# Keeping eight merge slabs in bf16 from SBUF instead of casting them in DRAM during the second scan

## Chip, cores and metric

The kernel runs on the 8 cores of one Trainium2 chip, each core with its own sequence of the prompt batch and its sixteenth of the sample group. The metric is the device time in microseconds of the slowest core.

## What is computed

One layer of a hybrid decoder. Every token block goes through a normalised input projection, three branches (causal pooling, a Mamba-2 scan, cross-attention into 256 memory tokens), and a gated merge:

```python
h = _rmsnorm(x, norm_w)
proj = jnp.einsum('bld,de->ble', h, w_in)
...
y_ssm, h_new = _ssd_scan(xs, dt, A, Bm, Cm, h0)
...
merged = (gates[:, :, 0] * (y_pool @ w_pool_out)
          + gates[:, :, 1] * (y_ssd @ w_ssd_out)
          + gates[:, :, 2] * (y_att @ w_att_out))
x_out = x + merged @ w_out
```

A prompt sequence has 2048 tokens; 128 sample sequences of 8 tokens, with their own states and memory caches, are computed beside it. All inputs are f32.

## The kernel before

The prompt is worked in four blocks t = 0 to 3 of 512 tokens. Each block has three stages: a **seam** (`pe_seam`: the first eight convolutions of the block, and the output projection `pe_out` of the block before), a **scan** of sixteen slots s = 0 to 15 (`pe_slot`, g, j = divmod(s, 4)), and a **merge** (`pe_merge`: gates and branch projections in the order of the list `MERGE`). The text calls them scan one and merge one (t = 0), scan two (t = 1), and so on. Between the matmuls of merge one lie small pieces of the sample group (`pe_place`, `act_place`, `dve_place`, `pool_place`): its convolution, its chunk and its pooling. They read blocks that earlier stages have left in DRAM (`s_xin<-spx`, `s_pxB<-stpx`, `s_zp<-spx`), fetched by the SP queue in the order of `sp_merge`.

The programs of PE, ACT, DVE, POOL and SP are written out by hand; each engine works its own list in order and stands at every semaphore wait until it is met.

**Weights.** They are cut into slabs of 128 x 4096. In DRAM (`wcat`) a slab is f32, 2 MB; in SBUF it is bf16, 1 MB. There are four slab buffers (`NSLAB`, tiles slab_71 to slab_74 in the listings), used in turn over `slab_list`. All slab loads are issued from POOL by `load_slabs` (L378), which casts on the way; the load of slab n waits until PE has done slab n - 4. `next_slab(key)` (L405) asks for all slabs up to four behind the named one.

Sixteen slabs belong to the merge: G00, G02, P00, P02, G01, P01a, P01b, G10 (here called the first eight, rows 0 to 7) and P10, G12, P12, G11, P11a, P11b, O0, O1 (the last eight, rows 8 to 15). O0 and O1 are the output projection, used in the seam behind the merge. The merges of t = 1 to 3 read all sixteen from a bf16 copy in DRAM, `wb`. That copy is made by `cast_slab` (L397), a DMA from `wcat` to `wb`, issued by POOL in `pool_slot` (L1686): rows 8 to 15 in the even slots of scan one, rows 0 to 7 in scan two. A cast waits for the cast two before it. So merge one reads its first eight slabs from `wcat` and its last eight from `wb`.

What lies around these instructions on POOL: in `pool_merge` (L1909) `next_slab` stands between the sample pieces; after its last two calls, for P11a and P11b, comes `pool_seam` (L1399), which begins with `pool_chead` (L696), the copy of three history columns ahead of each convolution. `act_tap3` (L703) waits for that copy before its third instruction, `chist`, which frees the PSUM bank of the convolution; PE has three such banks in its ring (`MMR`). The seam ends with four more `next_slab` calls and then `pool_hsd` and `pool_xdd` of slot 0 of the scan, for which PE waits in `pe_chunk`.

```python
            if n >= NSLAB:
                e.wait_ge(*filled(*slab_end.get(slab_list[n - NSLAB][0], ())))
```

Of the kernel before, what the change touches and what calls it, by code (L numbers as in the profile page):

```python
# [15 lines left out]
NSLAB = 4  # L16
SLABS = ["BC0", "X0", "ZS0", "QU0", "X1", "AP0", "BC1", "ZS1", "QU1", "X2", "AP1", "ZS2", "QU2", "X3", "AP2", "ZS3", "QU3", "AP3",
         "G00", "G02", "P00", "P02", "G01", "P01a", "P01b", "G10", "P10", "G12", "P12", "G11", "P11a", "P11b", "O0", "O1"]
# [6 lines left out]
class Board:  # L25
# [21 lines left out]
    def mark(self, name, *key, by=1):  # L47
        self.count[name] = self.count.get(name, 0) + by
        self.value[(name,) + key] = self.count[name]
        return self.sem(name), by  # L50

    def at(self, name, *key):
        return self.sem(name), self.value.get((name,) + key, 0)
# [17 lines left out]
    def filled(self, *key):  # L71
        b, n, _ = self.bank.get(key, (0, 0, 0))
        return self.sem("bank%d_full" % b), n
# [117 lines left out]
def build():  # L191
# [3 lines left out]
    mark, at, claim, full, filled, free, freed = bd.mark, bd.at, bd.claim, bd.full, bd.filled, bd.free, bd.freed  # L195
# [22 lines left out]
    wb_d = TT(nc.dram_tensor("wb", [16 * 128, 4096], BF16, kind="Internal"), 4096)  # L218
# [36 lines left out]
    slabs = sb.ring("slab", 4096, BF16, NSLAB)  # L255
# [94 lines left out]
    slab_list, slab_no, slab_end = [], {}, {}  # L350
# [24 lines left out]
                slab(("O%d" % cb, t), 4 + SLABS.index("O%d" % cb))  # L375
    loaded = [0]

    def load_slabs(e, upto):  # L378

        while loaded[0] <= min(upto, len(slab_list) - 1):  # L380
            n = loaded[0]
            key, index = slab_list[n]
            if n >= NSLAB:
                e.wait_ge(*filled(*slab_end.get(slab_list[n - NSLAB][0], ())))
            if key[0] in ("K", "V"):
                e.dma(slabs[n % NSLAB].a(0), (ck_d if key[0] == "K" else cv_d).a(index * 128 * 4096, [1, 4096])).then_inc(
                    *mark("slab%d_in" % (n % NSLAB), *key, by=16))
            else:
                src, row = wcat_d, index
                row_ = SLABS.index(key[0]) - 18 if key[0] != "M" else -1  # L390
                if row_ >= 0 and (key[1] or row_ >= 8):
                    src, row = wb_d, row_
                    e.wait_ge(*at("wb%d_out" % (row % 2), row))
                e.dma(slabs[n % NSLAB].a(0), src.a(row * 128 * 4096, [1, 4096])).then_inc(*mark("slab%d_in" % (n % NSLAB), *key, by=16))
            loaded[0] = n + 1

    def cast_slab(e, row):  # L397

        order = list(range(8, 16)) + list(range(8))
        n = order.index(row)  # L400
        if n >= 2:
            e.wait_ge(*at("wb%d_out" % (order[n - 2] % 2), order[n - 2]))
        e.dma(wb_d.a(row * 128 * 4096, [1, 4096]), wcat_d.a((22 + row) * 128 * 4096, [1, 4096])).then_inc(*mark("wb%d_out" % (row % 2), row, by=16))

    def next_slab(e, *key):  # L405

        load_slabs(e, slab_no[key] + NSLAB)

    def slab_at(key):
        return at("slab%d_in" % (slab_no[key] % NSLAB), *key)  # L410
# [5 lines left out]
    def pool_setup(e):  # L416
# [5 lines left out]
        def nxt():  # L422
            n[0] += 1
            return mark("const", n[0])

        load_slabs(e, 0)
        e.dma(dtw.a(0, [32, 8], [1, 32]), bass.AP(w_dt_d.h, 0, [[32, 128], [128 * 32, 8], [1, 32]])).then_inc(*mark("dtw_in", by=16))
        e.memset(ident_f.a(0), 0.0).then_inc(*nxt())
# [33 lines left out]
        e.wait_ge(*at("xt1_in", 0, 1))  # L462
        e.wait_ge(*at("xr1_in", 0, 3))
        load_slabs(e, NSLAB - 1)
        for j in range(4):
            pool_root(e, 0, j)
# [229 lines left out]
    def pool_chead(e, t, n):  # L696
        e.wait_ge(*at("taps", *conv_prev(t, n, 3)))
        if t:
            e.wait_ge(*at("msum", t - 1, 1, 1, 3))
        e.wait_ge(*(freed("x", t - 1, n) if t else at("const", "ident")))  # L700
        e.cp(cext[n % 3].a(0, [1, 3]), chist.a(CONV[n] * 3, [1, 3])).then_inc(*mark("chead", t, n))
# [232 lines left out]
    def pool_xdd(e, t, s):  # L934
        g, j = divmod(s, 4)
        e.wait_ge(*freed("cum", t))
        e.wait_ge(*freed("xT", t, s))
        e.wait_ge(*filled("st", *prev_s(t, s, 2)))
        e.tt(xdd[s % 2].a(0, [64, 8], [1, 64]), xdt[s % 2].a(0, [64, 8], [1, 64]), ecd.a(128 + j * 32 + g * 8, [1, 8], [0, 64]),
             ALU.mult).then_inc(*mark("xdd", t, s))  # L940

    def pool_hsd(e, t, s):

        g, j = divmod(s, 4)
        h = hst.a(g * 512, [64, 8], [1, 64])
        e.wait_ge(*freed("cum", t))
        e.wait_ge(*(at("hstb", *((t, s - 1) if j else (t - 1, g * 4 + 3))) if t or j else at("const", "all")))
        e.tt(h, h, ecd.a(256 + j * 32 + g * 8, [1, 8], [0, 64]), ALU.mult).then_inc(*mark("hsd", t, s))
# [143 lines left out]
    def pool_window(e, t, b8):  # L1092
        w = (2, 4, 8, 16)[b8 // 2]
        prev = (t, b8 - 2) if b8 >= 2 else (t - 1, b8 + 6)
        px = pext[b8 % 2]
        e.wait_ge(*at("dT", *prev))
        prev_rows(e, t)
        e.wait_ge(*(at("phist", t - 1, b8) if t else at("const", "ident")))
        e.cp(px.a(0, [1, 15]), phist.a(b8 * 15, [1, 15])).then_inc(*mark("phead", t, b8))
        e.wait_ge(*at("phead", t, b8))  # L1100
        e.wait_ge(*freed("u", t, b8))
        e.cp(phist.a(b8 * 15, [1, 15]), px.a(512, [1, 15])).then_inc(*mark("phist", t, b8))

        e.wait_ge(*at("dT", *((t, b8 - 1) if b8 else (t - 1, 7))))
        e.tt(ta.a(1, [1, 526]), px.a(1, [1, 526]), px.a(0, [1, 526]), ALU.add).then_inc(*mark("win", t, b8, 2))
        if w >= 4:
            e.wait_ge(*at("win", t, b8, 2))
            e.tt(tb.a(3, [1, 524]), ta.a(3, [1, 524]), ta.a(1, [1, 524]), ALU.add).then_inc(*mark("win", t, b8, 4))
        if w >= 8:
            e.wait_ge(*at("win", t, b8, 4))  # L1110
            e.tt(ta.a(7, [1, 520]), tb.a(7, [1, 520]), tb.a(3, [1, 520]), ALU.add).then_inc(*mark("win", t, b8, 8))
        if w >= 16:
            e.wait_ge(*at("win", t, b8, 8))
            e.tt(tb.a(15, [1, 512]), ta.a(15, [1, 512]), ta.a(7, [1, 512]), ALU.add).then_inc(*mark("win", t, b8, 16))
# [152 lines left out]
    def conv_group(g):  # L1267

        return [range(8, 12), range(16, 20), range(20, 24), ()][g]
# [411 lines left out]
    def pool_cache(e, t, g, pos):  # L1681
        if t >= 2:
            for m in cache_units(g, pos):
                next_slab(e, "KV"[t - 2], m)

    def pool_slot(e, t, g, j):  # L1686
        s = g * 4 + j
        if j < 3:
            pool_xdd(e, t, s + 1)
        if s < 15:  # L1690
            pool_hsd(e, t, s + 1)
        if t == 0 and s % 2 == 0:
            cast_slab(e, 8 + s // 2)
        if t == 1 and s < 12 and s % 3 < 2:
            cast_slab(e, s // 3 * 2 + s % 3)
        if j == 0:
            for n in conv_group(g)[:3]:
                pool_chead(e, t, n)
        elif j == 1:
            next_slab(e, "QU%d" % g, t)  # L1700
            pool_cache(e, t, g, 0)
            pool_cache(e, t, g, 1)
            pool_window(e, t, g * 2)
        elif j == 2:
            pool_cache(e, t, g, 2)
            if g < 3:
                pool_chead(e, t, conv_group(g)[3])
            pool_window(e, t, g * 2 + 1)
            if g == 0:
                pool_chead(e, t, 12)  # L1710
                pool_chead(e, t, 13)
            if g < 3:
                next_slab(e, "X%d" % (g + 1), t)
        else:
            if g == 0:
                pool_chead(e, t, 14)
                pool_chead(e, t, 15)
            if g < 3:
                pool_xdd(e, t, s + 1)
            next_slab(e, "AP%d" % g, t)  # L1720
            if g == 0:
                next_slab(e, "BC1", t)
            if g < 3:
                next_slab(e, "ZS%d" % (g + 1), t)
# [1536 lines left out]
    def pool_program(e):  # L3261
        loaded[0] = 0
        pool_setup(e)
        for t in range(4):
            pool_seam(e, t)
            for g in range(4):
                for j in range(4):
                    pool_slot(e, t, g, j)
            pool_merge(e, t)
        pool_seam(e, 4)  # L3270
        pool_tail(e)
# [171 lines left out]
```

## Time and profile before

| | us |
|---|---|
| median of 3 runs | 1717.35 (1716.17 to 1721.34) |
| the profiled execution | 1724.75 |
| its span on the slowest core, core 3 | 1723.2 |
| spans of the eight cores | 1688.5 to 1723.2 |
| PE, DVE, ACT, POOL busy on core 3 | 1376.9, 1013.7, 796.7, 548.6 |
| DMA queue of POOL (q0), share of the 16 DMA engines | 55.3% |
| DMA queue of SP (q1), share of the 16 DMA engines | 15.9% |

The trace is of one execution. Its own time is 1.5 us more than its span and 7.4 us more than the median of the runs. Busy shares are averages over the stages; what a wait costs is read in its stage, from the chain that ended last and from the gap before the matmul that was waiting. "To landing" is the time from a DMA's issue to its semaphore. Windows and times are microseconds from the start of the span.

### The profile page before, as it was taken

To read this page: it belongs to the slowest core of one execution; us is meant where nothing else is said; L and a number is where in the kernel's file an instruction comes from. 1 tells how busy PE (TensorE), PEld (TensorE's weight loads), DVE (VectorE), ACT (ScalarE), POOL (GpSimd) and SP (SyncE) were. 2 spreads that over 40 slices of the span, in tenths; PEclk is the share of its full clock that TensorE was granted. 3 is DMA by queue.
4 is the path that set the end of the run, shared out by engine and by line. 5 is a ranking of instruction groups with operands and counts; after the bars stand their busy time and mean duration, and the time that the engine had idled before them with its cause. 6 is when DMAs were issued, how large, how long until landed. Compare 5 with 4: busy or idle time off the path is not lost.

```text
span 1723.2 us, 29994 instructions; the slowest of 8 cores (1688.5 to 1723.2 us)
## 1 busy us (share of the span) xinstructions
PE 1376.9 (80%) x9074; PEld 707.2 (41%) x9074; DVE 1013.7 (59%) x1611; ACT 796.7 (46%) x1570; POOL 548.6 (32%) x759
## 2 busy tenths in 40 slices
PE   2888989777787888867887868689898778799994
PEld 1444545333333444423344334344343334355543
DVE  3566776463477678635377756654367675764343
ACT  2666665242256566522356555452245565452221
POOL 4123344211424144534223222343313222343201
PEclk9999999988899999989899989899999999899998
DMA  9798988864489799387748676837859558728654
GB/s 183 132 173 142 157 143 147 162 187 138 125 189 143 118 141 157 137 268 261 228 109 152 107 131 107 172 97 216 280 146 185 103 95 151 129 103 272 224 170 173
DMA packets 74006, 278.00 MB, mean 161 GB/s; under 512 B 13930, under 2 KB 21226, under 8 KB 52586
## 3 DMA queue, kind: packets, MB, share of 16 engines
q0 software_dynamic: 26752, 187.51, 55.3%
q1 hardware_dynamic: 47098, 88.57, 15.9%
q8 instruction: 78, 1.28, 0.3%
q14 instruction: 78, 0.64, 0.1%
HBM read 360.76 MB, written 54.43 MB: 241 GB/s over the span
## 4 chain that ended last, share of the span: by engine, by line
PE 42%; DMA 30%; DVE 9%; issue 8%; ACT 5%; POOL 2%; SPq 2%; DVEq 1%; ACTq 0%; POOLq 0%
PE psb L106 36%; DMA slab<-wcat 15%; DMA ssm_s<-s_h0n 5%; PE psb L105 4%; DMA s_xin<-spx 2%; PE psb L109 2%; DMA s_h0n<-sts 2%; DVE cacc L134 2%; SPq L156 2%; DMA nw_bc<-nw 1%; DMA xt<-xp 1%; DMA slab<-wb 1%; DMA s_cdg<-scd 1%; DVE xn L134 1%; ACT E L121 1%
## 5 line engine op out<-in xcount | busy, mean ns | idle before, releaser
L106 PE MATMUL psb<-hT,slab 128*128 128x512 bf16 x2560 | 618.9, 393 | 62.4 <-DVE gtmp L134 20.4
L106 PEld LDWEIGHTS psb<-hT,slab 128*128 128x128 bf16 x2560 | 251.6, 101 | 360.3 <-issue 111.5
L134 DVE SCALAR_TENSOR_TENSOR cacc<-cext,cwT,cacc 128x512 f32<-128x512 f32 x288 | 238.4, 835 | 25.2 <-ACT cext L121 4.3
L124 POOL TENSOR_TENSOR xdd<-xdt,ecd 128x512 bf16<-128x512 bf16 x64 | 70.0, 1094 | 384.1 <-DVE xdt L124 248.6
L106 PE MATMUL psb<-slab,hT 128*128 128x512 bf16 x512 | 129.6, 403 | 43.8 <-DMA slab<-wcat 33.2
L134 DVE SCALAR_TENSOR_TENSOR MT<-E,CBm 128x512 bf16<-128x512 f32 x128 | 99.5, 789 | 81.4 <-ACT E L121 81.0
L121 ACT ACTIVATE gt<-psb 128x512 f32<-128x512 f32 x96 | 56.5, 596 | 164.0 <-PE psb L106 164.0
L106 PE MATMUL psb<-ysT,slab 128*128 128x512 bf16 x512 | 116.0, 384 | 0.1
L124 DVE TENSOR_TENSOR s_h0n<-s_h0n,psb 128x512 f32<-128x512 f32 x64 | 43.4, 685 | 118.5 <-POOL s_h0n L124 74.7
L121 ACT ACTIVATE cacc<-psb,cbT,cwT 128x512 f32<-128x512 f32 x96 | 74.8, 779 | 82.6 <-PE psb L106 76.7
L124 POOL TENSOR_TENSOR s_h0n<-s_h0n,s_cdg 128x512 f32<-128x512 f32 x64 | 69.1, 1084 | 90.5 <-ACT s_h0b L121 90.1
L106 PEld LDWEIGHTS psb<-slab,hT 128*128 128x128 bf16 x512 | 50.0, 102 | 114.5 <-issue 70.2
L121 ACT ACTIVATE s_h0b<-s_h0n 128x512 bf16<-128x512 f32 x64 | 39.3, 627 | 113.6 <-DMA s_h0n<-sts 90.2
L156 POOL DMA_DIRECT2D slab<-wb x62 | 35.4, 572 | 154.0 <-PE psb L106 98.1
L124 POOL TENSOR_TENSOR st<-st,mhalf 128x1 f32<-128x1 f32 x36 | 31.7, 882 | 164.5 <-DVE st L131 164.4
L121 ACT ACTIVATE szs<-psb 128x512 f32<-128x512 f32 x64 | 38.3, 598 | 95.6 <-PE psb L106 95.5
L124 POOL TENSOR_TENSOR hst<-hst,ecd 128x512 f32<-128x512 f32 x64 | 70.1, 1096 | 36.5 <-ACT hst_b L121 25.5
L106 PE MATMUL psb<-SelR,lhsE 128*128 128x512 bf16 (+1 forms) x136 | 51.7, 387 | 37.4 <-ACT E L121 22.4
L121 ACT ACTIVATE E<-psb 128x512 f32<-128x512 f32 x128 | 76.0, 606 | 5.2 <-PE psb L106 3.1
L156 POOL DMA_DIRECT2D slab<-wcat x84 | 47.1, 564 | 87.9 <-PE psb L106 68.5
L121 ACT ACTIVATE hst_b<-hst 128x512 bf16<-128x512 f32 x64 | 40.4, 632 | 75.0 <-DVE hst L124 75.0
L106 PEld LDWEIGHTS psb<-ysT,slab 128*128 128x128 bf16 x512 | 49.8, 99 | 58.3 <-issue 3.1
(312 smaller groups left out, 2532.3 us busy)
## 6 DMA issues: line engine op xcount, KB each, us to landing
slab<-wcat POOLq DMA_DIRECT2D x84, 1024.0 KB, 15.2
slab<-wb POOLq DMA_DIRECT2D x62, 1024.0 KB, 7.3
wb<-wcat POOLq DMA_DIRECT2D x16, 1024.0 KB, 16.8
s_h0n<-sts SPq DMA_DIRECT2D x64, 256.0 KB, 6.1
ssm_s<-s_h0n SPq DMA_DIRECT2D x64, 256.0 KB, 6.8
xt<-xp SPq DMA_DIRECT2D x22, 512.0 KB, 8.0
slab<-ck POOLq DMA_DIRECT2D x8, 1024.0 KB, 14.0
slab<-cv POOLq DMA_DIRECT2D x8, 1024.0 KB, 12.6
```

The costliest lines, as they stand in the source:

```text
L105: return self.e.matmul(out, lhsT=lhsT, rhs=rhs, start=start, stop=stop, skip_group_check=True)
L106: return self.e.matmul(out, lhsT=lhsT, rhs=rhs, start=start, stop=stop)
L109: return Dry() if self.e is None else self.e.transpose(out, in_, ident)
L121: return self.e.activation(out=out, in_=in_, func=func, **kw)
L124: return Dry() if self.e is None else self.e.tensor_tensor(out=out, in0=in0, in1=in1, op=op)
L134: return Dry() if self.e is None else self.e.scalar_tensor_tensor(out=out, in0=in0, scalar=scalar, in1=in1, op0=op0, op1=op1)
L156: return Dry() if self.e is None else self.e.dma_start(out=out, in_=in_)
```

## The change

`cast_slab` now makes rows 0 to 7, in the even slots of scan one; scan two has none. Merge one reads rows 0 to 7 from `wb`, and rows 8 to 15 from `wcat`. These last eight are written to `wb` from the slab buffer by a new function, `keep_slab`: after the load of slab n, slab n - 3 is written out if it is one of them. `load_slabs` waits before it overwrites such a slab until PE is done with it and its write has landed.

```diff
+    def wb_row(key):
+        return SLABS.index(key[0]) - 18 if key[0] in SLABS else -1
+
+    def keep_slab(e, n):
+
+        key = slab_list[n][0]
+        row = wb_row(key)
+        if row >= 8 and key[1] == 0:
+            e.wait_ge(*slab_at(key))
+            e.wait_ge(*at("wb%d_out" % (row % 2), row - 2))
+            e.dma(wb_d.a(row * 128 * 4096, [1, 4096]), slabs[n % NSLAB].a(0)).then_inc(*mark("wb%d_out" % (row % 2), row, by=16))
...
             if n >= NSLAB:
-                e.wait_ge(*filled(*slab_end.get(slab_list[n - NSLAB][0], ())))
+                old = slab_list[n - NSLAB][0]
+                e.wait_ge(*filled(*slab_end.get(old, ())))
+                if wb_row(old) >= 8 and old[1] == 0:
+                    e.wait_ge(*at("wb%d_out" % (wb_row(old) % 2), wb_row(old)))
...
-                if row_ >= 0 and (key[1] or row_ >= 8):
+                row_ = wb_row(key)
+                if row_ >= 0 and (key[1] or row_ < 8):
...
+            if n >= 3:
+                keep_slab(e, n - 3)
...
         if t == 0 and s % 2 == 0:
-            cast_slab(e, 8 + s // 2)
-        if t == 1 and s < 12 and s % 3 < 2:
-            cast_slab(e, s // 3 * 2 + s % 3)
+            cast_slab(e, s // 2)
```

POOL, end of merge one and start of the seam of t = 1, before. `slab_72` receives O0; `slab_73` first holds P11a and then receives O1; `slab_74` first holds P11b and then receives X0. The `cext` copies are the convolution heads.

```order
L156 DMA slab_72<-wb 128x4096
L124 TENSOR_TENSOR st_64<-st_64,mhalf_49 128x1 x2
L156 DMA slab_73<-wb 128x4096
L156 DMA slab_74<-wcat 128x4096
L137 COPY cext_97<-chist_69 128x3
L137 COPY cext_98<-chist_69 128x3
```

The same place after the change:

```order
L156 DMA slab_72<-wcat 128x4096
L156 DMA wb<-slab_73 128x4096
L124 TENSOR_TENSOR st_64<-st_64,mhalf_49 128x1 x2
L156 DMA slab_73<-wcat 128x4096
L156 DMA wb<-slab_74 128x4096
L156 DMA slab_74<-wcat 128x4096
L137 COPY cext_97<-chist_69 128x3
L137 COPY cext_98<-chist_69 128x3
```

O0 and O1 now come from `wcat`, each is followed by the write of an earlier buffer, and the load of X0, with the `cext` copies behind it, waits for the second of these writes.

POOL, end of the seam of t = 1 and slot 0 of scan two, after the change. `slab_72` holds O0 and `slab_73` O1 until PE is done with them; the loads are QU0, X1, AP0 and BC1; `hst` and `xdd` are `pool_hsd` and `pool_xdd`.

```order
L156 DMA slab_72<-wcat 128x4096
L156 DMA wb<-slab_73 128x4096
L156 DMA slab_73<-wcat 128x4096
L156 DMA slab_74<-wcat 128x4096
L156 DMA slab_71<-wcat 128x4096
L124 TENSOR_TENSOR hst_77<-hst_77,ecd_126 128x512
L124 TENSOR_TENSOR xdd_111<-xdt_109,ecd_126 128x512
L124 TENSOR_TENSOR xdd_112<-xdt_110,ecd_126 128x512
L124 TENSOR_TENSOR hst_77<-hst_77,ecd_126 128x512
L137 COPY cext_99<-chist_69 128x3
```

Before, the second row was not there, and `L156 DMA wb<-wcat 32x16384` stood ahead of the last one.

## Rows read from the trace of the kernel before

**Rows 1.** Busy time by stretch, core 3: merge one; then seam and scan two.

```profile
313.00:469.40 156.40, 111.72 (x577) 52.50 (x578) 73.87 (x165) 46.75 (x85) 41.26 (x70) 0.87 0.58 153
476.20:720.50 244.30, 205.80 (x1234) 101.31 (x1231) 180.82 (x265) 145.76 (x293) 90.97 (x121) 0.95 0.81 140
```

**Rows 2.** The chain that ended last: start, length, what.

```profile
313.41 23.70 DMA s_xin<-spx
338.96 18.02 DMA s_xin<-spx
...
427.08 5.34 DMA s_pxB<-stpx
...
445.06 7.43 DMA s_zp<-spx
...
541.03 21.11 DMA slab<-wcat
```

**Rows 3.** Timeline of ACT: start, length, instruction, idle before it and releaser.

```profile
337.19 1.65 ACT L121 ACTIVATE s_cacc<-s_xin,cbT,cwT 128x128 f32<-128x128 f32 x4 [8.47 <-DMA s_xin<-spx]
...
357.06 1.65 ACT L121 ACTIVATE s_cacc<-s_xin,cbT,cwT 128x128 f32<-128x128 f32 x4 [8.63 <-DMA s_xin<-spx]
...
474.28 0.17 ACT L121 ACTIVATE chist<-psb 128x3 f32<-128x3 f32 x1
```

**Rows 4.** DMA queues in 311:331, then 331:361: packets, MB, share of 16 engines.

```profile
q0 software_dynamic: 254, 1.95, 61.7%
q1 hardware_dynamic: 366, 1.41, 24.2%
...
q0 software_dynamic: 338, 2.38, 46.6%
q1 hardware_dynamic: 1538, 3.57, 41.7%
```

**Rows 5.** Slab loads: f32 alone (443.35), two f32 (326.56), bf16 alone (368.78), two bf16 (379.52).

```profile
DMA to landing us min/median/max: 9.0/9.0/9.0
...
DMA to landing us min/median/max: 14.3/17.8/21.4
...
DMA to landing us min/median/max: 5.2/5.2/5.2
...
DMA to landing us min/median/max: 6.2/7.2/8.2
```

**Rows 6.** Timeline of PE at four waits.

```profile
359.33 5.82 PE L106 MATMUL psb<-hT,slab 128*128 128x512 bf16 x16 [10.63 <-ACT rb L121]
...
480.02 1.89 PE L106 MATMUL psb<-slab,mT 128*128 128x512 bf16 x8 [1.93 <-DMA slab<-wb]
...
507.53 8.57 PE L106 MATMUL psb<-slab,hT 128*128 128x512 bf16 x32 [4.90 <-DMA slab<-wcat]
...
562.28 3.32 PE L106 MATMUL psb<-slab,hT 128*128 128x512 bf16 x8 [5.39 <-DMA slab<-wcat]
```

**Rows 7.** Timeline of POOL: O0, O1, X0, convolution heads, QU0 to AP0, first xdd.

```profile
458.23 0.57 POOL L156 DMA_DIRECT2D slab<-wb  x1
...
468.18 0.57 POOL L156 DMA_DIRECT2D slab<-wb  x1 [8.28 <-PE psb L106]
468.75 0.55 POOL L156 DMA_DIRECT2D slab<-wcat  x1
469.82 0.44 POOL L137 COPY cext<-chist 128x3 f32<-128x3 f32 x3 [0.53 <-DVE mT L124]
...
503.92 1.63 POOL L156 DMA_DIRECT2D slab<-wcat  x3
...
520.76 1.35 POOL L124 TENSOR_TENSOR xdd<-xdt,ecd 128x512 bf16<-128x512 bf16 x1 [2.52 <-DVE xdt L124]
```

**Rows 8.** Landing of the loads issued at 468.18 and 468.75, least and most.

```profile
DMA to landing us min/median/max: 11.7/14.6/17.4
```

**Rows 9.** A store of 1 MB from SBUF to DRAM, by the DMA issues.

```profile
ssm_p<-hfin SPq DMA_DIRECT2D x1, 1024.0 KB, 7.1
```

More of the change, by code:

```diff
@@ L389, in load_slabs @@
                 src, row = wcat_d, index
-                row_ = SLABS.index(key[0]) - 18 if key[0] != "M" else -1
-                if row_ >= 0 and (key[1] or row_ >= 8):
+                row_ = wb_row(key)
+                if row_ >= 0 and (key[1] or row_ < 8):
                     src, row = wb_d, row_
@@ L394, in load_slabs @@
                 e.dma(slabs[n % NSLAB].a(0), src.a(row * 128 * 4096, [1, 4096])).then_inc(*mark("slab%d_in" % (n % NSLAB), *key, by=16))
+            if n >= 3:
+                keep_slab(e, n - 3)
             loaded[0] = n + 1
     def cast_slab(e, row):
[L399 to L402, printed above, removed]
+        if row >= 2:
+            e.wait_ge(*at("wb%d_out" % (row % 2), row - 2))
         e.dma(wb_d.a(row * 128 * 4096, [1, 4096]), wcat_d.a((22 + row) * 128 * 4096, [1, 4096])).then_inc(*mark("wb%d_out" % (row % 2), row, by=16))
```

## The prediction

> **What bounds the kernel now.** I read the spans of the cores, the busy time by stage, the chain that ended last, and then the timelines of PE, POOL and ACT where that chain leaves PE. Core 3 sets the time. In merge one PE is busy for 112 of 156 us, in seam and scan two for 206 of 244 [rows 1]. So the change, which touches only these two stretches, meets 45 us of PE idle time in the one and 38 us in the other, and can be worth something in both, with either sign.
>
> In merge one the chain hangs twice on transfers of the sample group, for 23.7 and 18.0 us [rows 2]. They are 256 KB each. ACT stands 8.5 and then 8.6 us for them, and behind the second lies `rb`, for which PE has been idle 10.6 us [rows 3, 6]. These transfers are slow because the DMA engines are full: in 311 to 361 POOL's queue takes 61.7% of 20 us and 46.6% of 30 us, together 26.3 us, and SP's 24.2% and 41.7%, together 17.4 us [rows 4]. Later in the merge the chain hangs on s_pxB (5.3 us) and s_zp (7.4 us) [rows 2]. In the seam PE waits 1.9 us for O1 and 4.9 us for ZS0; in scan two 5.4 us for ZS1 [rows 6], whose load took 21.1 us [rows 2] behind two casts.
>
> **The change, part by part.** My durations are these. An f32 slab alone lands after 9.0 us; of two f32 loads issued 0.5 us apart the second lands 7.1 us behind the first, so a queued one costs 7.6 us of the queue. A bf16 slab alone takes 5.2 us and a queued one 2.5 us (8.2 - 6.2 + 0.5) [rows 5]. No row shows a 1 MB write on POOL's queue. I bound it by the queued bf16 load, 2.5 us, and by the 1 MB store of `hfin`, 7.1 us to landing [rows 9]. I take 3 us behind a load that is still running, nearer to the first, because the queue is then already moving and both move the same bytes of bf16.
>
> *(a) First half of merge one: gain.* Of the first eight slabs the four loaded from 311 on, P02, G01, P01a and P01b, become bf16: 4 x (7.6 - 2.5) = 20 us less work for DMA engines that had 43.7 us of it. G10 and the earlier ones only relieve what follows. With s_xin there in time ACT could start the first sample convolution at 328.7 (337.2 - 8.5) instead of 337.2 [rows 3]. The transfer behind it is then bound by SP's own 17.4 us and four bf16 loads of 2.5 us, 27 us from 311.6, so about 340 instead of 357. The most that can come back ahead of `rb` is 8.5 + 8.6 = 17.1 us. The least is 8, if SP's queue itself is the bound for the second. I take **-15**.
>
> *(b) Second half of merge one: cost.* P10 to P11b are read as f32 and each is written out. Each of these loads comes 15 to 30 us ahead of its use, so 4 us more per load hide behind the projections. Two things are not free. P11b's load must wait for G12's write, which stands behind P11a's load, 9 + 3 us; POOL's next piece, though, waits for s_pxB until 427.1 + 5.3 = 432.4 [rows 2], which covers some 5 us of delay. But s_pxB now meets an f32 load and a write on the engines where there was nothing, and the two s_yd stores ahead of it and s_zp meet writes. Between 1 and 9 us; I take **+5**, nearly the price of one and a half writes, for three meetings.
>
> *(c) POOL's wait at the seam: cost, and the largest.* Before, POOL issued O1 at 468.2 and X0 at 468.8 and copied the heads at 469.8 [rows 7]. X0's buffer held P11b, which now must be written first, behind O1's load. P11a's write lands about 3 us after O0's f32 load (458.2 + 9.0), so at about 470 to 471, where O1's load starts; P11b's write follows. Before, one bf16 and one f32 load issued at 468.2 landed within 18 us, because SP fetches the block's residual rows at that time [rows 8]. One f32 load and one write are the same work with the order reversed, so P11b's write lands at about 487. Until then POOL stands, and behind it the head copies; ACT stands at the first `chist` (474.3 before [rows 3]), now at 488. PE can do two convolutions and then has no bank, so `pe_out` begins at about 488 instead of 476.2. O1 has landed by then, so its 1.9 us vanish [rows 6]. X0, issued at 487, lands at 497, before its use at about 504. That gives 12.3 - 1.9, and 0.6 for the DVE work that had been done meanwhile: **+11**. At least +3 (O1 and the write at their unloaded 9 + 3 us, 480), at most +16 (a write of 7 us).
>
> *(d) POOL's wait at the end of the seam: cost.* ZS0's wait of 4.9 us stays, as its load moves with PE. Behind it O0's write must land before QU0 is loaded, then O1's write, behind QU0, before X1 and AP0. QU0 goes out at about 522 instead of 504 + 11 = 515; O1's write lands 9 + 3 us later or a little more, at about 536. POOL then issues X1, AP0 and BC1 and comes to `xdd` at about 540, where it would have been at 520.8 + 11 + 1.3 = 533 to 534 at the end of it [rows 7]. PE waits for that `xdd` in slot 0. **+5.5**; between 0 and 8. QU0, X1 and AP0 themselves still land before their use.
>
> *(e) Scan two without casts: gain.* ZS1's load, issued at 541.0, lands at 550 instead of 562; PE was ready for it at 556.9 (562.28 - 5.39). The 5.4 us go; the eight matmuls behind it ran 3.32 us instead of 1.89 [rows 6], which is 1.4 us more; and POOL's cast issues, about as long as the 0.57 us of a slab load [rows 7], stood twice ahead of a head copy for which ACT waited. **-8**; between -5.4 and -11.
>
> Scan one keeps its eight casts in the same slots, with other rows, and merges two to four are as before: nothing. PE, DVE and ACT have the same instructions.
>
> Sum: -15 + 5 + 11 + 5.5 - 8 = **-1.5 us**. The profiled execution would become 1724.75 - 1.5 = 1723.3. It lies 7.4 us over the median of the runs, so the median becomes 1717.35 - 1.5, **1716**.
>
> *A rule against it.* A load alone and a queued one differ by 1.4 us in f32 and by 2.7 us in bf16 [rows 5]; that is what these rows show as the fixed part of a transfer, and most of it is already in the landing of the load ahead of each write. The Trainium skill, "DMA: Bandwidth & Descriptors", section "Anatomy of one DMA — SWDGE (gpsimd) path", gives about 2 us fixed, most of it until a write is confirmed and heaviest for HBM, plus bytes over 436 GB/s: by that, an estimate, 4.4 us for each of these writes, where I have 3. POOL waits for three of them in (c) and (d), so by the page the sum would be about +2.7 instead of -1.5.
>
> **The rivals.**
>
> *Short wait at the seam (faster).* If the round of O1 and P11b's write is done at about 480, because SP's loads finish ahead of it, (c) is +3 and the sum -9.5: **1708**. For it: the DMA engines are at 0.81 over the stretch [rows 1] and a write does not read HBM. Against it: the 17.4 us of X0's load [rows 8].
>
> *The write-backs hold POOL (slower).* Place: the end of merge one and of the seam. If a write lands 7 us after the load ahead of it, as `hfin` suggests [rows 9], (c) becomes +16, (d) +8 and (b) +9, while (a) and (e) stay: +10, **1727**. It decides the sign from the point where (c) and (d) together exceed 18 us; I have 16.5.
>
> *The first half keeps its wait (slower).* If the sample transfers are slow because SP's queue holds 17.4 us of its own work, (a) is below its range at -6 and the sum is +7.5: **1725**. Against it: POOL's queue had 61.7% of the engines in the first 20 us and SP's only 24.2% [rows 4].
>
> That the change doesn't do what it says is excluded by the listing of instructions: eight writes from slab buffers, no cast in scan two.
>
> **How the numbers follow.** A measurement of this kernel can tell about 0.3%, 5 us, from no change. Forecast, -5 to +5 around 1716: 0.35. Short wait: 0.34. Write-backs hold POOL: 0.20. First half keeps its wait: 0.11. So faster 0.34, same 0.35, slower 0.31. All five terms at their low ends give -17.1 + 1 + 3 + 0 - 11 = -24, at their high ends -8 + 9 + 16 + 8 - 5.4 = +20; that they all lie at one end is unlikely. The range, **1701 to 1732**, is 5 to 7 us past the outer cases, 1708 and 1727.
>
> **What would show it.** In the new trace: PE's gap ahead of `rb` gone or under 2 us, and merge one's first half shorter by some 15 us; the first `cext` copy of the seam about 15 to 20 us behind O1's issue instead of 1.6; the first matmul of `pe_out` late by 11 us relative to the end of the merge; QU0 and X1 no longer issued together but 12 to 14 us apart; no wait for ZS1. The prediction is wrong if the head copies follow O1's issue within 8 us, if s_xin still takes over 15 us twice, or if a PE wait for a slab of the last eight appears in merge one.

## The result and the profile after

The change makes the kernel slower: 1730.27 us median (1726.65 to 1733.57) against 1721.34 (1716.17 to 1724.45), in five runs each, a ratio of 1.006 with a 95% interval of 1.0033 to 1.0087. I had forecast no change, 1716 (-1.5 us), with a range of 1701 to 1732. The measured time lies inside that range, but the kernel is slower by more than the spread of the runs, and the two largest costs came out well above my terms.

To see where, I cut the program at five points of PE's timeline: the first matmul on `ypool` (merge one), the first on `ysT`, the first on `dtw` (seam), the first on ZS0, and the first on `ypool` again (merge two). The lengths between them, each the median over the eight cores of one profiled execution, in us:

| | scan one and before | merge one to `ysT` | `ysT` to seam | seam to ZS0 | scan two |
|---|---|---|---|---|---|
| before, two executions | 311.7, 310.1 | 51.4, 50.8 | 104.1, 102.6 | 34.4, 35.4 | 214.6, 215.1 |
| after, two executions | 310.8, 311.6 | 38.3, 40.2 | 116.2, 115.2 | 53.2, 53.4 | 214.0, 213.5 |
| difference of the means | +0.3 | -11.8 | +12.3 | +18.4 | -1.1 |

The second row of each kernel comes from two runs that only repeat them (in the experiments). The difference over the last four stages is +17.8 us; the measured ratio says 6 to 15.

The slowest core is now core 5, where [rows 6] shows core 3; lines of core 5 before the change stand below. PE's timeline after the change (start, length, instruction, idle before it and releaser):

```profile
337.21 3.61 PE L106 MATMUL psb<-hT,slab 128*128 128x512 bf16 x16 [1.63 <-DVE gtmp L134]
...
347.46 5.98 PE L106 MATMUL psb<-hT,slab 128*128 128x512 bf16 x16 [6.63 <-ACT rb L121]
...
433.44 3.57 PE L106 MATMUL psb<-hT,slab 128*128 128x512 bf16 x8 [21.54 <-DVE gtmp L134]
...
471.42 0.95 PE L106 MATMUL psb<-dtw,hT 128*128 128x32 bf16 x32 [1.15 <-ACT hT L121]
...
492.73 1.99 PE L106 MATMUL psb<-tri_p,nav 128*96 128x128 f32 x8 [11.75 <-ACT chist L121]
494.51 4.18 PE L106 MATMUL psb<-slab,mT 128*128 128x512 bf16 x16
...
523.46 8.48 PE L106 MATMUL psb<-slab,hT 128*128 128x512 bf16 x32 [4.05 <-DMA slab<-wcat]
```

The same core before the change, the first half of merge one and its longest wait in the second half:

```profile
343.92 6.44 PE L106 MATMUL psb<-hT,slab 128*128 128x512 bf16 x16 [9.24 <-DVE gtmp L134]
...
359.37 5.55 PE L106 MATMUL psb<-hT,slab 128*128 128x512 bf16 x16 [9.01 <-ACT rb L121]
...
434.51 3.57 PE L106 MATMUL psb<-hT,slab 128*128 128x512 bf16 x8 [12.78 <-DVE gtmp L134]
```

The matmuls behind `rb` start at 347.5 instead of 359.4. The gap in the second half of the merge grows from 12.8 to 21.5 us, and in the seam a new one of 11.75 us appears, for `chist`. The wait for O1 is gone, the one for ZS0 has stayed, and ZS1's [rows 6] is gone. The chain that ended last, in the same stretch (start, length, what):

```profile
332.15 12.95 DMA s_xin<-spx
...
389.32 5.54 DMA syd<-s_yd
396.58 11.80 DMA syd<-s_yd
409.19 3.85 DMA syd<-s_yd
413.84 9.82 DMA syd<-s_yd
425.82 5.14 DMA s_pxB<-stpx
438.27 5.73 DMA s_zp<-spx
444.86 9.05 DMA s_zp<-spx
460.21 13.69 DMA wb<-slab
475.00 16.06 DMA wb<-slab
```

Against [rows 2]: of the two s_xin waits one is left, with 13 us. Four stores of `s_yd`, one behind the other, now carry the chain for 31.0 us. On the same core before the change two of them did, for 8.2 us, and what followed took as long as it does now:

```profile
414.70 5.89 DMA syd<-s_yd
421.40 2.31 DMA syd<-s_yd
425.88 6.14 DMA s_pxB<-stpx
439.34 4.46 DMA s_zp<-spx
444.65 8.94 DMA s_zp<-spx
```

At the seam the chain now passes through the write-backs of P11a and P11b. POOL's timeline shows how it stands there:

```profile
409.77 0.59 POOL L156 DMA_DIRECT2D slab<-wcat  x1 [12.40 <-DMA wb<-slab]
...
459.65 0.57 POOL L156 DMA_DIRECT2D slab<-wcat  x1
460.21 0.54 POOL L156 DMA_DIRECT2D wb<-slab  x1
474.43 0.57 POOL L156 DMA_DIRECT2D slab<-wcat  x1 [12.58 <-DMA wb<-slab]
475.00 0.54 POOL L156 DMA_DIRECT2D wb<-slab  x1
491.60 0.53 POOL L156 DMA_DIRECT2D slab<-wcat  x1 [16.06 <-DMA wb<-slab]
492.12 0.43 POOL L137 COPY cext<-chist 128x3 f32<-128x3 f32 x3
...
527.58 0.57 POOL L156 DMA_DIRECT2D slab<-wcat  x1 [6.82 <-DMA wb<-slab]
528.15 0.54 POOL L156 DMA_DIRECT2D wb<-slab  x1
```

In [rows 7] the first head copy followed O1's issue by 1.6 us; here by 17.7 (474.43 to 492.12). For the load of O1 and the write of P11b, issued 0.57 us apart, the landings, least and most, are:

```profile
DMA to landing us min/median/max: 13.3/14.7/16.1
```

And ACT stands at its first `chist` for that copy:

```profile
492.41 0.17 ACT L121 ACTIVATE chist<-psb 128x3 f32<-128x3 f32 x1 [13.24 <-POOL cext L137]
```

### The profile page after: what moved, and what is told of

It is laid out like the page before. It is cut to its first block, busy times and chain, and to the rows that moved or that the text cites. A ratio compares the mean times of both kernels' runs of the same rounds, so it can differ in the third digit from the quotient of the medians.

```text
span 1727.0 us, 30002 instructions; the slowest of 8 cores (1703.8 to 1727.0 us)
## 1 busy us (share of the span) xinstructions
PE 1382.9 (80%) x9074; PEld 711.5 (41%) x9074; DVE 1013.6 (59%) x1611; ACT 796.7 (46%) x1570; POOL 549.7 (32%) x759
## 4 chain that ended last, share of the span: by engine, by line
PE 44%; DMA 25%; DVE 10%; issue 9%; ACT 6%; POOL 3%; SPq 1%; DVEq 1%; ACTq 0%; POOLq 0%
PE psb L106 38%; DMA slab<-wcat 10%; PE psb L105 4%; DMA ssm_s<-s_h0n 3%; DMA wb<-slab 3%; DVE cacc L134 2%; PE psb L109 2%; DMA s_h0n<-sts 2%; DMA syd<-s_yd 2%; DMA nw_bc<-nw 1%; DMA xt<-xp 1%; ACT E L121 1%; DMA s_zp<-spx 1%; ACT p L121 1%; DVE xn L134 1%
## 5 line engine op out<-in xcount | busy, mean ns | idle before, releaser
L134 DVE SCALAR_TENSOR_TENSOR cacc<-cext,cwT,cacc 128x512 f32<-128x512 f32 x288 | 238.8, 836 | 38.5 <-POOL cext L137 13.2
L121 ACT ACTIVATE s_h0b<-s_h0n 128x512 bf16<-128x512 f32 x64 | 39.2, 627 | 114.1 <-DMA s_h0n<-sts 78.2
L156 POOL DMA_DIRECT2D slab<-wcat x84 | 47.3, 566 | 122.3 <-DMA wb<-slab 60.6
L156 POOL DMA_DIRECT2D slab<-wb x62 | 35.4, 572 | 158.5 <-PE psb L106 90.6
L121 ACT ACTIVATE szs<-psb 128x512 f32<-128x512 f32 x64 | 38.2, 597 | 88.0 <-PE psb L106 87.9
L121 ACT ACTIVATE hst_b<-hst 128x512 bf16<-128x512 f32 x64 | 40.6, 634 | 72.7 <-DVE hst L124 72.7
## 6 DMA issues: line engine op xcount, KB each, us to landing
slab<-wcat POOLq DMA_DIRECT2D x84, 1024.0 KB, 12.4
```

Source lines behind the costliest of these rows:

```text
L121: return self.e.activation(out=out, in_=in_, func=func, **kw)
L134: return Dry() if self.e is None else self.e.scalar_tensor_tensor(out=out, in0=in0, scalar=scalar, in1=in1, op0=op0, op1=op1)
L156: return Dry() if self.e is None else self.e.dma_start(out=out, in_=in_)
```

## The experiments

All cut at the same landmarks, medians over the cores of one profiled execution. The two executions of each kernel above differ by up to 2 us in a stage. Ratios are to the kernel before, on the same chip.

| | to `ysT` | to seam | to ZS0 | scan two | ratio (95%) |
|---|---|---|---|---|---|
| before, mean of two | 51.1 | 103.4 | 34.9 | 214.9 | |
| after, mean of two | 39.3 | 115.7 | 53.3 | 213.8 | 1.006 (1.0033 to 1.0087) |
| e1_swap | 37.8 | 108.0 | 41.3 | 213.4 | 0.9953 (0.9924 to 0.9982) |
| e2_keep_n2 | 38.4 | 118.1 | 44.8 | 206.9 | 0.9999 (0.9973 to 1.0025) |
| e3_cast16 | 53.1 | 103.9 | 35.8 | 205.5 | 1.0131 (1.0079 to 1.0183) |
| e4_keep4 | 37.4 | 114.9 | 43.4 | 212.2 | 0.9991 (0.9959 to 1.0023) |
| e5_yd2 | 37.4 | 114.1 | 51.9 | 214.6 | 1.0059 (1.0041 to 1.0078) |
| e6_late | 38.0 | 107.7 | 41.0 | 206.7 | 0.9928 (0.9906 to 0.995) |
| e7_mix | 38.2 | 104.2 | 34.8 | 206.9 | 0.9854 (0.9817 to 0.989) |
| e8_double | 38.0 | 122.2 | 59.8 | 221.7 | |
| e9_mix_yd2 | 38.0 | 101.9 | 35.3 | 206.2 | 0.9868 (0.9825 to 0.9911) |

My theory after the trace: the write-backs cost, in the second half by meeting the sample's stores on the DMA engines, in the seam by holding POOL. The rivals: the f32 loads cost by themselves; and, in the second half, POOL's own waits.

**The swap without write-backs (e1_swap).** The last eight slabs are cast in DRAM in scan two. `KEEP` is empty, `CAST` is rows 8 to 15.

```diff
-        if row >= 8 and key[1] == 0:
+        if row in KEEP and key[1] == 0:
...
+        if t == 1 and s < 12 and s % 3 < 2 and s // 3 * 2 + s % 3 < len(CAST):
+            cast_slab(e, CAST[s // 3 * 2 + s % 3])
```

> The change without its write-backs: the first eight slabs are cast in scan one and read as bf16, the last eight are read as f32 in merge one and cast in DRAM in scan two, so only the order of the rows is swapped. Stage lengths as medians over cores (before / after: first half of merge one 51.4 / 38.3, second half 104.1 / 116.2, seam to the first matmul on ZS0 34.4 / 53.2, scan two 214.6 / 214.0). If the write-backs cost the second half and the seam: 38, 106, 37, 215, in all 9 to 12 us under before, about 1709. If the f32 loads alone cost the second half, because the sample's small stores meet them: 38, 113 or more, 37, 215, about 2 to 5 us under before. If POOL's wait is not what delays the seam but the f32 loads of O0 and O1, the seam stays over 45.

Measured: 37.8, 108.0, 41.3, 213.4 and 0.9953. The first-half gain is there in full, and the second half costs 4.6 us instead of 12.3. So the f32 loads pay for a good third of the second half and the write-backs for the rest. In the seam the f32 loads alone cost 6.4 of the 18.4 us (the cores lie between 36.0 and 44.3), which neither of my first two expectations had. More than half of it stands in PE's timeline of this kernel, in the row of O1:

```profile
465.62 3.33 PE L106 MATMUL psb<-slab,mT 128*128 128x512 bf16 x8 [4.17 <-DMA slab<-wcat]
```

O1 in f32, issued together with X0, lands after 14.6 us; PE waits 4.2 instead of 1.9, and the eight matmuls behind the wait take 3.33 us instead of 1.89 [rows 6], together 3.7 us. The rest was not traced.

**Each write-back one slab earlier (e2_keep_n2).**

```diff
-            if n >= 3:
-                keep_slab(e, n - 3)
+            if n >= 2:
+                keep_slab(e, n - 2)
```

> The change with each write-back issued one slab earlier (slab n - 2 behind the load of slab n), so that the buffer's next load waits less; the bytes are the same. If the seam is late because POOL stands behind P11b's write: the first head copy follows O1's issue within 2 us, the seam falls from 53 to about 38 to 42, and the time from 1730 to about 1716 to 1720. If it is the load on the DMA engines, the seam stays at 50 or more. The second half of merge one keeps its 116 us (within 3) if it is the bytes that cost there, and falls under 110 if it is POOL's waits.

Measured: the seam falls by 8.5 us to 44.8, scan two by 6.9 to 206.9, and the time is that of the kernel before. The seam is above the 38 to 42 that I expected, and its cores differ widely, from 40.6 to 50.8. On the slowest core POOL now waits 2.4 us there and not 16.1:

```profile
470.15 0.57 POOL L156 DMA_DIRECT2D slab<-wcat  x1 [8.31 <-PE psb L106]
473.16 0.53 POOL L156 DMA_DIRECT2D slab<-wcat  x1 [2.44 <-DMA wb<-slab]
473.68 0.54 POOL L156 DMA_DIRECT2D wb<-slab  x1
474.21 0.43 POOL L137 COPY cext<-chist 128x3 f32<-128x3 f32 x3
```

The first head copy follows O1's issue by 4.1 us, where I expected 2. The bytes are the same, so in the median 8.5 us of the seam and 6.9 of scan two are POOL's waits and not traffic. The second half stays at 118.1, although the load that had waited 12.4 us for a write there (409.77 above) now waits for none:

```profile
406.08 0.59 POOL L156 DMA_DIRECT2D slab<-wcat  x1 [8.45 <-PE psb L106]
```

So there it is the bytes, not POOL's waits.

**All sixteen casts in scan one (e3_cast16).**

```diff
-        if t == 0 and s % 2 == 0:
-            cast_slab(e, s // 2)
+        if t == 0:
+            cast_slab(e, s)
```

Merge one reads only from `wb`, and `keep_slab` does nothing.

> No write-backs and no casts in scan two: all sixteen slabs are cast in scan one, one in each slot, and merge one reads only bf16. It measures the first-half gain and the scan-two gain of my sum without the two costs. If they were sized right: first half 38, second half 104, seam 34 to 36, scan two 207 (8 less). Scan one pays for eight more casts: its DMA engines are 0.89 busy, eight more of about 7 us are 56 us of queue, so between 5 and 35 us more; in all between 1700 and 1730. If scan two does not shorten by more than 2 us, the casts there cost nothing and term (e) was wrong.

Measured: scan two 205.5, 9.4 less, so term (e) stands, and second half and seam are as before. Scan one pays 33 us (344.7 against 311), and the time, 1.3% over the kernel before, is above the 1700 to 1730 that I expected. The other miss is the first half, 53.1 instead of 38, though every load in it is bf16. On POOL the last casts go out right ahead of the merge:

```profile
334.66 0.56 POOL L156 DMA_DIRECT2D wb<-wcat  x1
342.64 0.53 POOL L156 DMA_DIRECT2D wb<-wcat  x1 [0.50 <-DMA wb<-wcat]
```

The s_xin transfer issued at 348.1 then hangs for 31.6 us in the chain. So bf16 loads alone do not give the gain of (a): here they are all bf16 and the casts still in POOL's queue take the gain back. What counts is how much work that queue holds when the sample's transfers start.

**Write-backs for four slabs only (e4_keep4).** As e1_swap with KEEP = (8, 9, 10, 11), and the other four cast in scan two.

> Write-backs only for P10, G12, P12 and G11; P11a, P11b, O0 and O1 are cast in DRAM in the first slots of scan two. If the second half pays for writes that meet the sample's stores: it stays at 112 to 117, the seam falls to about 37, the time is about 1719 to 1723. If the second half pays for the f32 loads: it is the same as in the swap without write-backs, within 2 us.

Measured: 114.9 against 108.0 of the swap: four writes cost the second half 6.9 us. The seam is 43.4, not 37; O0 and O1 are read as f32 here as in e1_swap, where it was 41.3.

**A second s_yd buffer (e5_yd2).**

```diff
-        if g:
-            e.wait_ge(*at("yd_out", g - 1))
+        if g >= 2:
+            e.wait_ge(*at("yd%d_out" % (g % 2), g - 2))
...
-        e.act(sm.yd.a(0), pf[bd.of(*key)].a(0), AF.Copy).then_inc(*free(*key))
+        e.act(sm.yd[g % 2].a(0), pf[bd.of(*key)].a(0), AF.Copy).then_inc(*free(*key))
```

> The change with a second s_yd buffer, so that ACT needn't wait for the store of the group before; all transfers are as in the change. If the second half of merge one is 12 us longer because the four s_yd stores (3.8, 11.8, 3.9 and 9.8 us to landing, one behind the other) meet loads and write-backs on the DMA engines: it falls from 116 to between 104 and 110 and the time by 5 to 10 us. If POOL's waits for the write-backs or the slabs' own lateness cost there: it stays within 2 us of 116. The seam stays at 53 in both.

Measured: 114.1 against 115.7, and 1.0059: my theory of the single buffer falls. The chain of this kernel shows why:

```profile
395.66 11.81 DMA syd<-s_yd
408.27 5.09 DMA syd<-s_yd
415.88 10.72 DMA s_pxB<-stpx
433.90 6.76 DMA s_zp<-spx
```

The stores overlap in part, but SP issues s_u and s_pxB only when all of them have landed (`sp_sL_first`), and s_pxB then meets the same traffic, 10.7 us instead of 5.1.

**Casts of scan two from slot 3 on (e6_late).** As e1_swap, with `if t == 1 and s in (3, 4, 6, 7, 9, 10, 12, 13)`.

> The swap without write-backs, but the eight casts of scan two begin in slot 3 instead of slot 0. If the casts cost in scan two only because the first two stand ahead of ZS1's load: scan two is 206 to 208 instead of 213.4, as without any cast (205.5), and the time is about 6 us under the swap. If each cast costs alike through its traffic: scan two stays at 211 or more.

Measured: scan two 206.7 against 213.4, ratio 0.9928. Eight casts are there and cost nothing more than none (205.5): only the first two, ahead of ZS1's load, did. In e1_swap PE waits for ZS1 on all eight cores, 4.3 to 9.5 us; in e6_late on none.

**Other rows first (e7_mix).**

```diff
+    FIRST_CAST, THEN_CAST = [3, 4, 5, 6, 13, 12, 15, 14], [0, 1, 2, 7, 8, 9, 10, 11]
+    THEN_SLOTS = [3, 4, 6, 7, 9, 10, 12, 13]
...
-                if row_ >= 0 and (key[1] or row_ < 8):
+                if row_ >= 0 and (key[1] or row_ in FIRST_CAST):
...
-            cast_slab(e, s // 2)
+            cast_slab(e, FIRST_CAST[s // 2])
+        if t == 1 and s in THEN_SLOTS:
+            cast_slab(e, THEN_CAST[THEN_SLOTS.index(s)])
```

No write-backs; a cast waits for the last one on its own semaphore.

> No write-backs; scan one casts P02, G01, P01a, P01b, P11b, P11a, O1 and O0, scan two, from slot 3 on, the other eight. Merge one then has f32 loads only where nothing waits: ahead of it and in its middle. If the first-half gain comes from P02 to P01b being bf16: 38 to 40 there. Second half 104 to 107, because G11 to P11b no longer meet the s_yd stores in f32. Seam 34 to 36 against 41.3 of the swap, if O0 and O1 in f32 cost the 7 us there. Scan two 207. In all about 18 to 22 us under before, 1698 to 1702. If G10 and the first three slabs in f32 take the gain back, the first half is over 44.

Measured: 38.2, 104.2, 34.8, 206.9 and 0.9854, about 25 us under the kernel before and the best of all. Each stage length is where it was expected. The time is 25 us less rather than 18 to 22, of which the four stages account for 20. Against e6_late only the choice of rows differs, and it gives 3.5 us in the second half (P11a and P11b no longer f32) and 6.2 in the seam (O0 and O1).

**Every write-back twice (e8_double).** In `keep_slab` the same `e.dma` once more, to a second tensor. One profile, no timed comparison.

> The change with every write-back issued twice, the second time to another place in DRAM: twice the write bytes, and POOL waits for the second. If a write costs the queue 2.5 to 3 us as I took: the seam grows from 53 by about 6 (two writes in its chain), scan two by about 3. The second half grows by 3 to 12 us if writes that meet the sample's stores are what costs there, and by under 2 if it is the f32 loads.

Measured: second half +6.5, seam +6.5, scan two +7.9, where I had expected 3. Two doubled writes lie in the seam's chain and two ahead of `xdd`, so one more queued write costs POOL 3.3 to 4.0 us. On POOL the load of X0 shows it:

```profile
499.88 0.53 POOL L156 DMA_DIRECT2D slab<-wcat  x1 [19.84 <-DMA wb<-slab]
```

It is 19.8 us instead of 16.1.

**The mixed order with two s_yd buffers (e9_mix_yd2).** The edits of e7_mix and e5_yd2 together.

> The mixed order of casts with the second s_yd buffer. Where the s_yd stores no longer meet f32 loads and write-backs, a second buffer can take away only ACT's wait for a store of 2 to 6 us: the second half falls from 104 by 0 to 3 us and the time is that of the mixed order or up to 3 us less, 1695 to 1699.

Measured: 101.9 in the second half, 2.3 less, but 0.9868 in time, within the interval of e7_mix.

**Both kernels once more (c1_before, c2_after).**

> The kernel before once more, for its stage lengths. In the first trace the stages behind merge two, which the change doesn't touch, are together 8 to 9 us longer than in the change. If that is only this execution: they come out at 824 us (median over cores, from the seam of t = 2 on) instead of 832, and the first stages stay at 51.4, 104.1, 34.4, 214.6 within 2 us each. If the change really shortens them, they stay at 830 or more.

> The change once more, for its stage lengths: 38.3, 116.2, 53.2, 214.0 within 2 us each if they are a property of the kernel; from the seam of t = 2 on 824 us.

Measured: the first stages repeat within 2 us. From the seam of t = 2 on, before gives 834.8 and 824.3 us, after 824.1 and 834.4. Those stages vary by 10 us from one execution to the next, and no effect of the change is seen in them.

## Why the prediction was wrong, step by step

**(a) First half, -15 (-8 to -17): right within its range, -11.8.** On core 5 PE's wait behind the first s_xin transfer fell from 9.2 to 1.6 us; the one ahead of `rb` fell only from 9.0 to 6.6 us and not under 2, as the second s_xin transfer still took 13 us. The rival by which the first half keeps its wait is refuted. e3_cast16 refines the mechanism.

**(b) Second half, +5 (1 to 9): this step failed, +12.3.** I saw that the s_yd stores, s_pxB and s_zp would meet loads and writes, and priced these meetings at one and a half writes in all. On core 5, s_pxB took 5.1 us instead of 6.1, and the two s_zp transfers of the chain 14.8 together instead of 13.4: nothing to speak of. The whole price shows in the four s_yd stores. Each waits for the one before it (`act_s_yd`), and from the issue of the first to the landing of the last they took 22.9 us before (400.8 to 423.7) and 34.3 us after (389.3 to 423.7), 11.4 us more. Where they may overlap (e5_yd2), s_pxB behind them takes the price over. Their issues and landings (least, median, most) and the queues in the stretch in which they ran, on core 5 before (400 to 424) and then after (389 to 424; packets, MB, share of 16 engines):

```profile
L156 SPq DMA_DIRECT2D syd<-s_yd x4: 319/320/320, 400.8 to 421.4; - x4
DMA to landing us min/median/max: 2.2/3.9/5.9
q0 software_dynamic: 288, 2.10, 28.3%
```

```profile
DMA to landing us min/median/max: 3.8/7.7/11.8
q0 software_dynamic: 721, 5.18, 62.4%
q1 hardware_dynamic: 1201, 1.61, 15.2%
```

So the term had to be summed over the four stores one behind another, each about twice as long, and not over the moved bytes. Its parts, by the experiments: 4.6 us for the f32 loads (e1_swap), nearly all of it for P11a and P11b (e7_mix), and 6.9 for the first four writes (e4_keep4), which leaves under 1 for the rest.

**(c) Seam, +11 (3 to 16): the mechanism was right and the size too small, +18.4.** The round that I named was sized well: from O1's issue to the landing of P11b's write it took 16.6 us (474.43 to 475.00 + 16.06), where I had 16.5, and the write landed 3.4 us behind O1's load (16.1 - 13.3 + 0.57). What lay around it was not. The round began later, as P11a's write landed 14.3 us behind the issue of O0 and not 12, so the head copies came 20.7 us behind the seam's start (492.12 - 471.42) where I had 18.6. PE stood for its bank already at the cumulative sum, `tri_p`, and not at `pe_out`, so `pe_out` starts 23.1 us behind the seam's start and not 18.6. And I had read the term from core 3 alone. Its seam was the longest of the eight before, 38.1 us against a median of 34.4, with a wait of 1.9 us for O1 to give back. It grew to 52.2, by 14.1 and not by 18.4. The parts of the 18.4, in the order in which the runs add them: f32 loads 6.4 (e1_swap), writes without much waiting 3.5 (e2_keep_n2 less e1_swap), POOL's wait 8.5 (after less e2_keep_n2).

**(d) `xdd`, +5.5 (0 to 8): right, +6.9** (213.8 less 206.9 of e2_keep_n2; 8.3 against e3_cast16, which has no writes at all). The waits of PE in scan two show it by name (us in total, times, longest):

```profile
PE psb L106 <- POOL xdd L124: 6.3, 1, 6.3
```

**(e) No casts in scan two, -8: right, -8 to -9.4** (e2_keep_n2, e3_cast16), and e6_late confirms that ZS1's load was the place. The wait of 5.4 us that I read on core 3 was the shortest of the eight; on the others it was 7.4 to 10.5.

With all five terms at their measured sizes the sum is +17.8 instead of -1.5; with (b) and (c) alone put right it would have been +13.2. The rival that came true is the second, the write-backs that hold POOL. It decided by the rule that I gave, (c) and (d) over 18 us together: they are 25. But its reason, a write of 7 us, is not borne out. The write of P11b landed 3.4 us behind the load ahead of it. A further queued write costs 3.3 to 4.0 us (e8_double), which lies between my 3 and the 4.4, an estimate, that I worked out from the Trainium skill, "DMA: Bandwidth & Descriptors", section "Anatomy of one DMA — SWDGE (gpsimd) path". Even with the 4.4 of the Trainium skill the sum would have been +2.7.

What stays open: the four stages add up to +17.8 us and the runs to about +10. The slowest cores of the two pairs of profiles differ by 13 us in the mean (1727.0 and 1739.1 against 1723.2 and 1717.0), so part of it is that a median core is not the slowest one; the rest was not traced.

## What to carry to other kernels

When a change moves traffic from one stretch to another, price it by the small transfers that stand one behind another in the chain there, each one, and not by the moved bytes. Read such a price on more than the slowest core: here it had the longest seam before and the shortest wait for ZS1. A wait for a write to land does not only delay the next load: look at what else the issuing engine has to do behind it. And ask first whether the cost can be avoided by order alone: choosing which eight slabs to cast early, and starting the late casts three slots later, gave 25 us with no new instruction.

## What the runs showed of the hardware

With POOL's queue at 62.4% of the DMA engines (389 to 424, core 5), the four 256 KB stores on SP's queue took 3.8 to 11.8 us, 7.7 in the median. In the kernel before, with 28.3% (400 to 424), they took 2.2 to 5.9 us, 3.9 in the median. The Trainium skill, "DMA: Bandwidth & Descriptors", section "Queues, rings and completion order", says that each DMA engine goes round robin between the queues that have work for it; that a store takes twice as long beside the busier queue agrees with it. In the changed kernel f32 loads followed by a write landed after 10.1 to 14.2 us where an f32 load alone had taken 9.0 [rows 5].
